# Ring slots by the holder that ends first, spatial weights and states early in the load order, two own buffers for the second tile of step 0, sums and products placed later

### Which function is being tuned?

```python
def even_mixer(xn, conv_hist, h0, ...):        # layers 0 and 2
    proj = xn @ w_in                           # 1024 -> 2048, columns [u | v | gate | x_B]
    u = gelu(proj[..., :512])
    v = rmsnorm(gelu(proj[..., 512:1024]), v_norm)
    a_out = u * (tril(W_s) v + b)              # 8 head groups, inside chunks of 128 positions
    xc, conv_new = causal_conv(x_B, conv_hist, conv_w, conv_b)      # width 4
    hs, h_new = rg_lru(xc, h0, ...)            # gates: sigmoid(xc @ w); h = a h + sqrt(1 - a^2) i xc
    return concat([a_out, hs * gelu(gate)]) @ w_out, v, conv_new, h_new

def multi_pool(xn, hist, ...):                 # layers 1 and 3
    # four channel groups: causal mean over 2/4/8/16 positions minus xn, then @ wp + bp, * scale

def reference(...):
    for layer in range(4):
        x = x + (even_mixer if layer % 2 == 0 else multi_pool)(rmsnorm(x, norm_mix[layer]), ...)
        x = x + square(relu(rmsnorm(x, norm_ffn[layer]) @ w1)) @ w2     # 1024 -> 4096 -> 1024
    return rmsnorm(x, norm_final), and v, the convolution, recurrence and pooling states
```

### Which lines change?

Six things change. Every place inside a mixer goes through `place`, a piecewise linear map of the old offsets (`base` + offset) whose knots are in tables; the second tile of a half now begins its work from offset 1.1 on 0.4 of a unit later. A ring unit takes the slot whose present holder has the earliest planned end, and its load waits for that holder; unit 1 waits for the second prompt tile. The loads of the start are asked for in another order: vectors, prompt tile 0, spatial weights, then (after the first v unit) prompt tile 1, samples and states; tiles 1 to 3 share the HT buffer. Tile 1 of layer 0 has its normalised input and its concatenated output in XN (XNT1, CAT1). TensorE's sums of squares are placed two steps of the norm behind the squares (they were 0.02 of a unit behind). The gate products move from 0.25 to 0.38 behind the convolution's start, with what follows them, and the pool products and their additions by 0.2. The arithmetic is the same. The diff is cut to its core; the lines left out replace `b + offset` by `place(l, t, offset)`.

```diff
+POINTS = (0, 1.1, 2.05, 3.05, 4.05, 5, 6.05, 7.05, 8)
+PACE = {k: list(POINTS) for k in [(s, i) for s in range(6) for i in range(2)]}
+PACE.update({k: [5 + y + 0.4 * (i == 1) for i, y in enumerate(v)] for k, v in PACE.items() if k[1]})
+MLPN = {s: [13.05, 13.6, 14.2, 14.1] for s in range(6)}
...
+        XNT1 = XNR[:, 0:4096].rearrange("p (c n) -> p c n", c=8)
+        CAT1 = XNR[:, 4096:8192].rearrange("p (c n) -> p c n", c=8)
...
+        def place(l, t, x):
+
+            s = 2 * l + (0 if t < 2 else 1)
+            knots = PACE[(s if s < 2 else 2 + s % 4, 1 if t in (1, 3, 4) else 0)]
+            for x0, y0, x1, y1 in zip(POINTS, knots, POINTS[1:], knots[1:]):
+                if x <= x1 or x1 == POINTS[-1]:
+                    return 16 * s + y0 + (x - x0) * (y1 - y0) / (x1 - x0)
...
                                                      (6, "g", 2, mG, (l, e, 0 if e == 4 else 3))):
-                        units.append((b + off + 0.08, b + off + 0.5, (nm, l, t), wi[:, :, blk * 512:(blk + 1) * 512],
+                        units.append((place(l, t, off + 0.08), place(l, t, off + 0.5), (nm, l, t), wi[:, :, blk * 512:(blk + 1) * 512],
                                       count, key))
                     for h in range(2):
-                        units.append((b + 7.08 + 0.5 * h, b + 7.42 + 0.5 * h, ("o", l, t, h),
+                        units.append((place(l, t, 7.08 + 0.5 * h), place(l, t, 7.42 + 0.5 * h), ("o", l, t, h),
                                       wo[:, :, h * 512:(h + 1) * 512], mO, (l, e, h if e == 4 else h * 4 + 3)))
...
-        slot_of = {u[2]: n for n, u in enumerate(units)}
+
+        slot_of, held, holder = {}, [], [None] * 4
+        for n, u in enumerate(units):
+            i = min(range(4), key=lambda i: (-99 + i) if holder[i] is None else units[holder[i]][1])
+            held.append(holder[i])
+            holder[i], slot_of[u[2]] = n, i
 
         def unit_ready(eng, key):
-            n = slot_of[key]
-            eng.wait_ge(dRing[n % 4], n)
-            return RING[n % 4]
+            i = slot_of[key]
+            eng.wait_ge(dRing[i], key)
+            return RING[i]
...
-        def norm_place(kind, l, t):
+        def norm_step(kind):
+            return 0.05 if kind == "mlp" else 0.1
+
+        def norm_place(kind, l, t, x):
...
             if kind == "mix":
-                return (base(s, t) + (0.9 if t == 4 else 0.05)), 0.1
...
+                return place(l, t, x + (1.08 if t == 4 else 0.05))
             if kind == "mlp":
-                return 16 * s + (13.05, 13.55, 13.05, 13.55, 14.05)[t], 0.055
-            if s == 8:
-                return 16 * s + (0.3, 7.0)[t], 0.1
-            return 16 * s + 0.3 + (t - 2) * 3.0, 0.1
+                m = MLPN[s if s < 2 else 2 + s % 4]
+                return 16 * s + m[(0, 1, 0, 1, 2)[t]] + x
+            return 16 * s + x + ((0.3, 7.0)[t] if s == 8 else 0.3 + (t - 2) * 3.0)
...
-            return -9 + t + 0.1 * c if t < 2 else (1.2 if t == 2 else 3.6) + 0.04 * c
+            return (-9, 2.5, 3.6, 5.5)[t] + 0.04 * c
+
+        def xnt(l, t):
+            return XNT1 if (l, t) == (0, 1) else XNT
+
+        def cat(l, t):
+            return CAT1 if (l, t) == (0, 1) else CAT
+
+        def state_place(l, at, k):
+            return (at + 1 if l else 3) + 0.2 * k
...
-                        pe.wait_ge(dX[t % 2], t)
+                        pe.wait_ge(dX[min(t, 1)], t)
...
-                yield -5.5
+                yield 2.9
...
-                    mm = handle.transpose(ps[:, c * 16:(c + 1) * 16], WR[0:NS, c * 128:(c + 1) * 128],
+                    mm = handle.transpose(ps[:, c * 16:(c + 1) * 16], XSS[:, c * 128:(c + 1) * 128],
...
                 for c in range(8):
-                    yield at + d * c + 0.02
+                    yield norm_place(kind, l, t, d * c + 2 * d)
                     if c == 0:
                         ps = bank("norm", (kind, l, t), aRs, (kind, l, t, 0))
+                    pe.wait_ge(kConst, "ones")
...
-                    yield b + lru(j) + 0.25 + 0.005 * (j % 2)
+                    yield place(l, t, lru(j) + 0.38 + 0.005 * (j % 2))
...
                 for g in range(4):
-                    yield b + 1.15 + 0.3 * (2 * g + 1) + 0.3
+                    yield place(l, t, 1.15 + 0.3 * (2 * g + 1) + 0.5)
...
-                            yield b + lru(j) + (0.2, 0.3, 0.4, 0.5, 0.56)[step] + 0.01 * p
+                            yield place(l, t, lru(j) + (0.2, 0.42, 0.52, 0.57, 0.62)[step] + 0.01 * p)
...
                 for c in range(8):
-                    yield b + (1.12, 1.56, 1.12, 1.56)[t] + 0.06 * c
+                    yield place(l, t, 1.12 + 0.06 * c)
                     dve.wait_ge(aRs, ("mix", l, t, 1))
                     x_ready(dve, "mix", l, t, c)
-                    if t:
+                    if (l, t) == (0, 1):
+                        dve.wait_ge(mTr, ("x", 0, 7))
+                    elif t:
                         dve.wait_ge(mG, (l, t - 1, 3))
                     elif l:
                         dve.wait_ge(mSel, l - 1)
                     gain = MIX0 + l * 8 + c
-                    stt(XNT[:, c, :], X[:, c, t * 512:(t + 1) * 512], VECT[:, gain:gain + 1], RS[:, :], op0=ALU.mult,
+                    stt(xnt(l, t)[:, c, :], X[:, c, t * 512:(t + 1) * 512], VECT[:, gain:gain + 1], RS[:, :], op0=ALU.mult,
                         op1=ALU.mult).then_inc(*vXn.up(("mix", l, t, c)))
                 if t == 3:
-                    yield from sample_norm("mix", l, b + 0.9 + 0.7, S_XT[:, :, :])
...
             def cat_free(l, t):
-                if t:
+                if (l, t) == (0, 1):
+                    dve.wait_ge(mTr, ("x", 0, 7))
+                elif t:
                     dve.wait_ge(mO, (l, t - 1, 7))
                 elif l:
...
-                yield c + 0.42
+                yield place(l, t, c + 0.5)
...
-                yield c + 0.62
+                yield place(l, t, c + 0.7)
...
-                    yield b + 1.15 + 0.3 * (m // 2 * 2 + 1) + 0.4 + 0.05 * (m % 2)
+                    yield place(l, t, 1.15 + 0.3 * (m // 2 * 2 + 1) + 0.6 + 0.05 * (m % 2))
...
                 at = -9
-                for n, (_, _, _, src, _, _) in enumerate(units):
-                    if n >= 4:
-                        at = max(at, units[n - 4][1] + 0.03)
+                for n, (_, _, key, src, _, _) in enumerate(units):
+                    if held[n] is not None:
+                        at = max(at, units[held[n]][1] + 0.03)
+                    elif n == 1:
+                        at = 1.02
                     yield at
-                    if n >= 4:
-                        pool.wait_ge(units[n - 4][4], units[n - 4][5])
+                    if held[n] is not None:
+                        pool.wait_ge(units[held[n]][4], units[held[n]][5])
                     elif n == 0:
                         pool.wait_ge(dX[0], 0)
-                    handle.dma_start(out=RING[n % 4][:], in_=src).then_inc(*dRing[n % 4].up(n))
+                    elif n == 1:
+                        pool.wait_ge(dX[1], 1)
+                    i = slot_of[key]
+                    handle.dma_start(out=RING[i][:], in_=src).then_inc(*dRing[i].up(key))
...
                 for t in range(4):
-                    yield (-12, -11.9, -7, -6)[t]
-                    if t >= 2:
-                        sp.wait_ge(mTr, ("x", t - 2, 7))
-                    handle.dma_start(out=XS[t % 2], in_=I["x_p"][t * 512:(t + 1) * 512, :].rearrange(
-                        "(tb p) d -> p tb d", p=128)).then_inc(*dX[t % 2].up(t))
+                    yield (-12, -11.5, 0.5, 1.5)[t]
+                    if t == 1:
+                        sp.wait_ge(dRing[slot_of[("v", 0, 0)]], ("v", 0, 0))
+                    elif t:
+                        sp.wait_ge(mTr, ("x", t - 1, 7))
+                    handle.dma_start(out=XS[min(t, 1)], in_=I["x_p"][t * 512:(t + 1) * 512, :].rearrange(
+                        "(tb p) d -> p tb d", p=128)).then_inc(*dX[min(t, 1)].up(t))
 
...
-                yield -11.95
+                yield -12.5
...
-                handle.dma_start(out=WR[0:NS, :], in_=I["x_s"]).then_inc(*dX[2].up("xs"))
+                yield -11
+                handle.dma_start(out=XSS, in_=I["x_s"]).then_inc(*dX[2].up("xs"))
+                for k in range(4):
+                    src = I["st_h"][0] if k == 0 else I["st_conv"][0, :, k - 1, :]
+                    handle.dma_start(out=RT[k][0:NS, :], in_=src).then_inc(*dSt[k % 2].up((0, k)))
...
-                yield at - 0.3
+                yield at - 0.3 if l else -11.9
                 if l:
                     sp.wait_ge(mS, (l - 2, 3, 3))
-                else:
-                    sp.wait_ge(mTr, "xs")
                 handle.dma_start(out=WRAW[:], in_=I["sgu_w"][e_].rearrange("h t s -> t h s")).then_inc(*dWr.up(l))
...
                 handle.dma_start(out=VNB[:], in_=I["v_norm"][e_].partition_broadcast(128)).then_inc(*dSgu.up((l, 16)))
```

(54 more changed lines are left out.)

146 lines of the change are left out of this document (76 added, 70 removed).

### Where does the old version spend its time?

How to read it: one execution, slowest core, us unless ns; L and a number is a source line. 1 busy time by engine, 2 the same in 40 slices (tenths; PEclk the granted TensorE clock), 3 DMA queues, 4 the chain that set the end, 5 groups by cost and what they waited for, 6 DMA issues and landing times.

```text
span 2784.7 us, 40977 instructions; the slowest of 8 cores (2766.1 to 2784.7 us)
## 1 busy us (share of the span) xinstructions
PE 2428.6 (87%) x13426; PEld 1281.8 (46%) x13426; DVE 1226.5 (44%) x1957; ACT 891.0 (32%) x1627; POOL 714.1 (26%) x967
## 2 busy tenths in 40 slices
PE   2675977899999998998878997789999999999997
PEld 1231433345556544454444543334555644446664
DVE  1444443433662655255424444343556365533324
ACT  1544351324223221333314335152422322132322
POOL 1110231213333323232122223122323233223330
PEclk7786998899999999999989999899999999999998
DMA  9454453638334434345364544444634444345541
GB/s 203 74 80 57 61 76 51 94 54 137 61 58 73 76 61 60 58 71 85 53 91 70 86 73 76 72 81 71 105 61 61 69 69 71 55 74 97 79 84 62
DMA packets 200911, 212.26 MB, mean 76 GB/s; under 512 B 7848, under 2 KB 193360, under 8 KB 200676
## 3 DMA queue, kind: packets, MB, share of 16 engines
q0 software_dynamic: 187296, 185.87, 44.7%
q1 hardware_dynamic: 13412, 23.76, 3.0%
HBM read 386.56 MB, written 10.89 MB: 143 GB/s over the span
## 4 chain that ended last, share of the span: by engine, by line
PE 70%; DVE 10%; issue 8%; ACT 5%; DMA 5%; POOL 0%; DVEq 0%; SPq 0%; ACTq 0%; POOLq 0%
PE ps L609 53%; PE ps L540 4%; DMA ring<-w_in 3%; DVE TR L1260 2%; PE ps L403 2%; PE ps L463 2%; PE ps L440 2%; PE ps L521 2%; PE ps L488 2%; DVE X L1333 2%; DVE CAT L1269 1%; DMA VTM<-sgu_w 1%; DVE XN L1023 1%; DVE TR L1245 1%; ACT TR L832 1%
## 5 line engine op out<-in xcount | busy, mean ns | idle before, releaser
L609 PE MATMUL ps<-XN,ring 128*128 128x512 bf16 (+2 forms) x5120 | 965.0, 344 | 48.6 <-DMA ring<-ffn_w 37.1
L609 PE MATMUL ps<-HT,ring 128*128 128x512 bf16 (+3 forms) x5120 | 951.4, 344 | 15.8 <-POOL HT L1542 8.5
L609 PEld LDWEIGHTS ps<-XN,ring 128*128 128x128 bf16 x5120 | 504.3, 99 | 460.9 <-issue 75.0
L609 PEld LDWEIGHTS ps<-HT,ring 128*128 128x128 bf16 x5120 | 500.1, 99 | 439.3 <-issue 50.9
L1542 POOL TENSOR_TENSOR HT<-RT 128x512 bf16<-128x512 f32 (+2 forms) x480 | 443.5, 927 | 655.0 <-ACT RT L893 653.8
L893 ACT ACTIVATE RT<-ps 128x347 f32<-128x347 f32 (+2 forms) x640 | 327.5, 515 | 832.7 <-PE ps L609 807.1
L1333 DVE TENSOR_TENSOR X<-X,ps 128x512 f32<-128x512 f32 (+3 forms) x640 | 368.6, 582 | 239.0 <-PE ps L609 229.4
L1340 DVE TENSOR_TENSOR HT<-RT 128x512 bf16<-128x512 f32 (+2 forms) x160 | 99.0, 619 | 608.2 <-ACT RT L893 606.8
L1441 POOL DMA_DIRECT2D ring<-ffn_w x128 | 115.6, 904 | 574.9 <-PE ps L609 551.4
L699 ACT ACTIVATE SQ<-X 128x512 bf16<-128x512 f32 x288 | 171.3, 623 | 69.3 <-PE ps L403 35.5
L403 PE MATMUL ps<-SQ,ONES 128*128 128x512 bf16 x288 | 106.1, 400 | 45.8 <-ACT SQ L699 43.0
(11 more groups left out here) (192 smaller groups left out, 1594.6 us busy)
## 6 DMA issues: line engine op xcount, KB each, us to landing
ring<-ffn_w POOLq DMA_DIRECT2D x128, 1024.0 KB, 9.9
ring<-w_in POOLq DMA_DIRECT2D x32, 1024.0 KB, 11.5
ring<-w_out POOLq DMA_DIRECT2D x16, 1024.0 KB, 9.4
y_p<-XBUF SPq DMA_DIRECT2D x32, 256.0 KB, 2.4
XN<-x_p SPq DMA_DIRECT2D x2, 2048.0 KB, 13.2
HT<-x_p SPq DMA_DIRECT2D x2, 2048.0 KB, 16.8
XNT<-st_pool SPq DMA_DIRECT2D x4, 480.0 KB, 9.3
pool_s<-st_pool SPq DMA_DIRECT2D x2, 896.0 KB, 10.5
```

What stands on the lines that cost most here:

```text
L609: mm = handle.matmul(PS[b][:, 0:N], W[:, k, mi * 128:(mi + 1) * 128], rhs, start=(k == 0), stop=(k == 7))
```

### How long did it take before?

| | |
|---|---|
| time, median of 3 runs | 2793.17 us (2787.05 to 2813.1) |
| the profiled execution's own time | 2786.62 us |
| its span, slowest core (all cores) | 2784.7 us (2766.1 to 2784.7 us) |
| mean granted TensorE clock of the cores | 0.937 to 0.940 of full speed |
| busy: TensorE, VectorE, ScalarE, GpSimd | 2428.6, 1226.5, 891.0, 714.1 us |
| chain that ended last | TensorE 70%, VectorE 10%, issue 8%, ScalarE 5%, DMA 5% |
| weight units in the ring, time to landing | 9.4 to 11.5 us |

### Faster or slower?

Faster: a run takes 4.4% less time than it did.

The kernel after the change took 2735.45 us in the median of 10 runs (2671.8 to 3045.84), the kernel before 2800.35 us in 10 (2787.05 to 3100.96). The upper runs of both are disturbed; without them the ratio is 0.9561, 95% interval 0.9498 to 0.9623. Of the 2793.17 us that the prediction started from, this is 2670.6 us.

The account below looks back on a forecast made before the run. TensorE, busy 2428.6 of 2784.7 us, was taken to set the end. Gains of 25 + 10 + 85 = 120 us, with some 10 us back, took 110 us off 2793: 2683 us, range 2615 to 2745.

Parts of the forecast that it names:

- The start: Start of the kernel: with tile 0, spatial and v weights asked for first, the x projection comes about 25 us earlier.
- the bound that was named: Start: more than about 25 us isn't likely, as tiles 1 to 3 share one buffer and TensorE must transpose tile 2 first.
- The cause named first, the late spatial weights: Start: raw spatial weights land 29.3 us after the step before them, so the x projection begins only at 108.4 us.
- Own buffers and late sums in the rest of step 0: Rest of step 0, a chain through ScalarE and VectorE: own buffers and later sums give perhaps 10 us more.
- The ring: After 280 us: loads take the slot whose holder ends first, gaining 40 of 59 us of TensorE's waits for ring units.
- half a step: Ring loads after 280 us: with the new slot rule a load starts half a step or so earlier.
- Late sums and products: After 280 us: sums, pool and gate products placed later, behind ready MLP products, gain 45 of 93 us of TensorE's waits.
- The 10 us taken off for new waits: Whole kernel: some 10 us of the 120 us gain come back because new waits appear where old ones go.

### Why the prediction's total was right and its terms were not

The time fell by 4.4% (ratio 0.9561, 0.9498 to 0.9623, or 2670.6 us from 2793.17), and 2683 us with a range of 2615 to 2745 had been forecast. The main cause is the rule by which a weight unit takes a ring slot. With this rule alone in the old kernel, the time from the first MLP product to the last fell by 86.7 us on core 3 and 67.1 us on core 7 (2482.2 to 2395.5 and 2467.3 to 2400.2 us), and with the old rule put back into the new kernel the fastest run was 82 us longer (2754.1 against 2671.8 us). All the rest of the change made that stretch 1.7 us longer on core 3 and 7.8 us shorter on core 7. The second cause is step 0 with its new order of loads: the first MLP product starts 27.5 us earlier on core 3 and 25.0 us on core 7 (259.11 to 234.07 us). On core 7 these terms, 67.1, 7.8 and 25.0 us, make 99.9 of the 100.7 us by which its span fell (2766.1 to 2665.4). That the total was forecast so well is in part luck, as two misses offset each other.

- **The start: 25 us earlier were expected, 28.5 us measured at the x projection** (103.44 to 74.96 us on core 7), with tile 2's landing as the bound that was named: its load lands at 68.34 us, after 16.15 us, TensorE waits the last 5.6 us of them, and the transposes and the projection follow. The cause named first, the late spatial weights, wasn't enough by itself. With these weights alone asked for first in the old kernel the ratio was 1.0007 (0.9953 to 1.0061): TensorE waited 31.3 us for the next landing, while the DMA engines were full from 20 to 60 us (share 1.08 and 1.06). The kernel after also asks later for tiles 1 to 3 and the later weight units, and earlier for the samples and states; which of these freed the front isn't shown by a run of its own. The Trainium skill says in "DMA: Bandwidth & Descriptors", section "Issuing engines are not separate DMA queues", that transfers started by different engines run on the same 16 DMA engines and interleave. The trace agrees, as the 512 KB of spatial weights on SyncE's queue needed 30.64 us beside the prompt tiles and GpSimd's weight units, and 6.1 us when they were asked for first.
- **Own buffers and late sums in the rest of step 0: 10 us were expected, none came.** The stretch from the first x projection to the first MLP products of the chain took 168.0 us before and 170.5 after. With the buffers shared again these products came 1.05 us later, so the wait that the buffers removed wasn't the last one in this chain through ScalarE and VectorE. With the sums close behind their squares again the first MLP product came 3.6 us later (237.65 against 234.07 us on core 7). What took these few microseconds back in the full change stays open.
- **The ring: 40 of 59 us of waits were expected, 67 to 87 us came.** This is the mis-sized term, for three reasons. All waits for ring units went, not two thirds: 47.4 us on core 7 and 66.2 on core 3, where 67.1 and 86.7 us were gained. The loads are issued in order, so one late holder kept back others whose slots were free: in step 1 of the old kernel no unit was asked for during 41 us, and then four within 3 us. With the slot rule alone these four went out 9 to 25 us earlier (core 7, counted from the first product of the step), which was enough; half a step, as had been forecast, would be 200 us. And a wait costs more than its length, since TensorE came out of it at half its clock:

```profile
455.97 1.89 PE L609 MATMUL ps<-HT,ring 128*128 128x512 bf16 x8
...
474.35 3.57 PE L609 MATMUL ps<-XN,ring 128*128 128x512 bf16 x8 [7.85 <-DMA ring<-ffn_w]
479.91 3.57 PE L463 MATMUL ps<-XNT,ring 128*128 128x512 bf16 x8 [1.46 <-DMA ring<-w_in]
```

  These are rows of core 7's timeline before the change: eight products take 1.89 us ahead of the waits and 3.57 us behind them. The granted clock was 1.00 from 456 to 462 us, and 0.50 from 474.35 to 478 us, after 7.8 us in which TensorE did nothing; these are the levels of 2.4 and 1.2 GHz. The Trainium skill gives 426.7 ns from start to start for a product of 512 columns at the lower clock and 215.7 at the full one ("TensorE: Matmul & The Clock Gate", section "Wait — 56ns, not 53.3ns?"). The trace agrees: the starts of these products lie 426 to 427 ns apart behind the waits and 215 to 216 ns ahead of them. Summed over steps 1, 4 and 5 of core 7 (the busy times of windows on whole microseconds), this is before and then with the slot rule alone, for the same work:

```profile
sum 1178.00, PE 1033.74 PEld 505.46 DVE 498.41 ACT 409.19 POOL 281.52; mean PE 344.58 PEld 168.49 DVE 166.14 ACT 136.40 POOL 93.84
```

```profile
sum 1110.00, PE 1009.60 PEld 499.77 DVE 497.49 ACT 409.17 POOL 283.10; mean PE 336.53 PEld 166.59 DVE 165.83 ACT 136.39 POOL 94.37
```

  The first number of a row is the time in all. TensorE's busy time (PE) fell by 24.1 us and its idle time (the difference) by 43.9 us, 68 us together, while the granted clock of the three stretches rose from 0.92, 0.95 and 0.94 to 0.95, 0.98 and 0.97. In the kernel after, whose late places bring new waits, the busy time is 1021.4 us, about half way back.
- **Late sums and products: 45 of 93 us were expected, 8 us at most came.** The step that failed is the one that counted half of each visible wait as time gained. On core 7 the waits for squares, pooled channels and gate inputs fell from 117.3 to 48.5 us, 68.8 us less, and those of the MLP products for additions and squares and of the gate products for free banks rose from 17.1 to 72.4 us, 55.3 us more. ScalarE, VectorE and GpSimd have the same work; when TensorE no longer stops for it at one product it stops at the next that needs a result or a bank. By the steps: the five steps other than 1, 4 and 5 gained 11 us on core 7 (1290.3 to 1279.3), and in steps 1, 4 and 5 the late places cost 3 to 8 us (1109.9 to 1113.1 on core 7, 1110.1 to 1117.7 on core 3).
- **The late products repair only what the other new places cost.** With the gate and pool products put back close, the fastest run took 2704.79 us (33 us more); with the sums of squares put back close, 2673.86 us (no change). But with both close, as in the old kernel with the slot rule alone, the steps took 2395.5 and 2400.2 us, as with both late (2397.2 and 2392.4). Undoing the late products by itself would have told a false story here. Whether the late sums or the new map of places harm the close products stays open, as the old kernel with the slot rule lacks both.
- **The 10 us taken off for new waits** were far too few: 55.3 us of them came. The total held because the ring's excess of 27 to 47 us, with these 10, covered what the late places (37 us or more) and the rest of step 0 (10 us) did not bring. That is luck and not a sign that the terms were right.
- **Readings that were wrong:** the description of the change says that the second tile of a half begins its work from offset 1.1 on 0.4 of a unit later. The table raises only the knot at 1.1; from offset 2.05 on the old offsets stand, so that the work between the two is squeezed. The sums and products were said to be placed 0.05 to 0.2 of a step later; the kernel moves them by 0.08 to 0.2 of a unit, and a step has 16 units. No term of the sum was worked out from either.

### What carries over to other kernels?

Where one engine issues loads in order into a ring shared by units of different lifetimes, give each load the slot that comes free first: a fixed rotation makes one long holder stop all loads behind it, and the burst that follows can't land in time. Price a wait of TensorE by its length and the half-clock products behind it. Moving a product later trades its wait for another; before crediting it, ask which result or bank the products moved ahead of it will want, and test edits that touch the same order by all four combinations with everything else held fixed, not by undoing one at a time.

### What had not been expected

- The slot rule brought more than all waits for ring units showed: 67.1 us on core 7 against 47.4 us of waits, and 86.7 against 66.2 on core 3.
- With the sums of squares close behind their squares, nine times as much wait for squares (49.2 against 5.4 us) left the time as it was (2673.86 against 2671.8 us, fastest runs).
- Loads of 1 MB that are asked for together land one behind another: in the old kernel the units asked for from 465.3 to 468.0 us took 8.8 us for the first and 25.8 us for the last, those alone about 10 us.
